# Recurrent decoder step with experts on one core: x delivered transposed, the first projection chunk accumulated row block by row block, norm applied to its results

### What does this kernel compute?

```python
def _rmsnorm(x, g):
    return x * lax.rsqrt(jnp.mean(x * x, axis=-1, keepdims=True) + EPS) * g

xn = _rmsnorm(x, ln1_g)
proj = xn @ w_in                       # (tokens, 1024) @ (1024, 3072)
q, fx, v, g, xr, gr = split(proj)      # six chunks of 512 columns
# xr -> causal convolution of width 4 -> RG-LRU, gated by gelu(gr)
# q, fx, v, g -> HGRN2, 4 heads of 128
x = x + concat(group_a, group_b) @ w_out
x = x + hier_moe(_rmsnorm(x, ln2_g))   # 32 experts, 2 per token
y = _rmsnorm(x, final_g)
```

### What does the change do?

The host lays out the inputs: x transposed (`x_t`, 128 partitions of channels), `w_in` and `w_out` by chunk, the gate weights as full block-diagonal matrices, the router's weights in one array, and all small parameters by channel in one array `small`. The sync engine's queue loads `small`, then `x_t` in four pieces of two row blocks; ScalarE's queue loads the first chunk's weights in four pieces beside it. VectorE multiplies each block by the gain (`XGN`), ScalarE squares it, and VectorE adds the squares. TensorE accumulates three of the four column blocks in six PSUM banks, row block by row block; a product with a matrix of ones gives every partition the mean square of each token; the fourth column block follows in the two banks that were used for it. VectorE multiplies these results by the tokens' scale (`RBC`), and makes `XNT` for the other chunks from `XGN` and `RBC`. The rows of x are loaded after the second chunk's weights.

```diff
         @block.sync
-            sp.dma_start(X[:, 0, :], x_rows(0)).then_inc(s_x[0], 16)
-            for i in range(1, NT):
-                sp.dma_start(X[0:ROWS[i], i, :], x_rows(i)).then_inc(s_x[i], 16)
...
-            for j in range(8):
+            sp.dma_start(PARAM[:], small).then_inc(s_par, 16)
+            for i in range(KD // 2):
+                sp.dma_start(XTR[:, 2 * i:2 * i + 2, :], x_t[:, 2 * i:2 * i + 2, :]).then_inc(s_xt[i], 16)
+            for j in range(1, 8):
                 if j >= 2:
                     sp.wait_ge(s_wc_free, j - 1)
...
+                src = w_in[ORDER[j]] if j < 6 else w_out[j - 6]
+                for half in range(2):
+                    sp.dma_start(WC[:, j % 2, 4 * half:4 * half + 4, :], src[:, 4 * half:4 * half + 4, :]).then_inc(s_wc[j % 2], 16)
                 if j == 1:
...
+                    sp.dma_start(BD[:], gate_w).then_inc(s_bd, 16)
+                    sp.dma_start(WR[:], router_w).then_inc(s_rt, 16)
+                    sp.dma_start(RB[:], router_b.to_broadcast([P, GROUPS + NE])).then_inc(s_rt, 16)
+                    for i in range(NT):
+                        sp.dma_start(X[0:ROWS[i], i, :], x_rows(i)).then_inc(s_x[i], 16)
...
         @block.scalar
+            for i in range(KD // 2):
+                act.dma_start(WC[:, 0, 2 * i:2 * i + 2, :], w_in[ORDER[0], :, 2 * i:2 * i + 2, :]).then_inc(s_w0[i], 16)
...
+            for k in range(KD):
+                if k % 2 == 0:
+                    act.wait_ge(s_xt[k // 2], 16)
+                act.activation(SQ[:, k, :], XTR[:, k, :], ACT.Square).then_inc(s_sq, 1)
+            for hf in range(2):
+                act.wait_ge(s_ms, hf + 1)
+                act.activation(RBC[:, hf * HALF:(hf + 1) * HALF], PS[6 + hf][:, 0:HALF], ACT.Sqrt, scale=1.0 / D,
+                               bias=EPSC[:]).then_inc(s_std, 1)
...
-            for m in range(NH):
-                halves("xr", m, XRt, 3, ACT.Copy)
...
         (VectorE)
-            invert_root(0, 0)
-            dve.wait_ge(s_gain[0], 16)
-            for i in range(NT):
-                if i + 1 < NT:
-                    invert_root(i + 1, i + 1)
-                evac_xt("xt", i, G1)
...
+            dve.wait_ge(s_par, 16)
+            for k in range(KD):
+                if k % 2 == 0:
+                    dve.wait_ge(s_xt[k // 2], 16)
+                dve.tensor_scalar(XGN[:, k, :], XTR[:, k, :], G1[:, k:k + 1], None, ALU.mult).then_inc(s_xgn, 1)
+                if k >= 1:
+                    dve.wait_ge(s_sq, k + 1)
+                    if k >= 2:
+                        dve.wait_ge(s_sum, k - 1)
+                    dve.tensor_tensor(SUM, SQ[:, 0, :] if k == 1 else SUM, SQ[:, k, :], ALU.add).then_inc(s_sum, 1)
...
+            for hf in range(2):
+                dve.wait_ge(s_std, hf + 1)
+                rbc = RBC[:, hf * HALF:(hf + 1) * HALF]
+                dve.reciprocal(rbc, rbc).then_inc(s_rbc, 1)
+
+            def evac_xr(n, bank):
+                m, hf = n // 2, n % 2
+                dve.wait_ge(s_x0, n + 1)
+                if n < 2:
+                    dve.wait_ge(s_rbc, n + 1)
+                dve.tensor_tensor(XRt[:, m, 3 + hf * HALF:3 + (hf + 1) * HALF], PS[bank][:, 0:HALF],
+                                  RBC[:, hf * HALF:(hf + 1) * HALF], ALU.mult).then_inc(s_xr, 1)
+
+            for n in range(6):
+                evac_xr(n, n)
+            for k in range(KD):
+                dve.tensor_tensor(XNT[:, k, :], XGN[:, k, :], RBC, ALU.mult).then_inc(s_xnt, 1)
...
+            for n in (6, 7):
+                evac_xr(n, n)
             dve.wait_ge(s_param, 1)
             for m in range(NH):
-                await_read(dve, ("xr", m, 1))
+                dve.wait_ge(s_xr, 2 * (m + 1))
                 cstep(dve.tensor_scalar(XCt[:, m, 0:SEQ], XRt[:, m, 0:SEQ], PARAM[:, CW + m:CW + m + 1],
                                         PARAM[:, CB + m:CB + m + 1], ALU.mult, ALU.add))
...
         (TensorE)
-            for i in range(NT):
-                pe.wait_ge(s_xs, i + 1)
-                transpose_rows("xt", i, i)
...
+            pe.wait_ge(s_ones, 1)
+            for k in range(KD):
+                pe.wait_ge(s_xgn, k + 1)
+                if k % 2 == 0:
+                    pe.wait_ge(s_w0[k // 2], 16)
+                if k == KD - 2:
+
+                    pe.wait_ge(s_sum, KD - 1)
+                    for hf in range(2):
+                        pe.matmul(PS[6 + hf][:, 0:HALF], ONES[:], SUM[:, hf * HALF:(hf + 1) * HALF], start=True, stop=True).then_inc(s_ms, 1)
+                for n in range(6):
+                    m, hf = n // 2, n % 2
+                    ins = pe.matmul(PS[n][:, 0:HALF], WC[:, 0, k, m * P:(m + 1) * P], XGN[:, k, hf * HALF:(hf + 1) * HALF],
+                                    start=(k == 0), stop=(k == KD - 1))
+                    if k == KD - 1:
+                        ins.then_inc(s_x0, 1)
+            for hf in range(2):
+                pe.wait_ge(s_std, hf + 1)
+                for k in range(KD):
+                    ins = pe.matmul(PS[6 + hf][:, 0:HALF], WC[:, 0, k, 3 * P:4 * P], XGN[:, k, hf * HALF:(hf + 1) * HALF],
+                                    start=(k == 0), stop=(k == KD - 1))
+                ins.then_inc(s_x0, 1)
+            pe.wait_ge(s_x0, 8)
+            pe.sem_inc(s_wc_free, 1)
+            pe.wait_ge(s_xnt, KD)
...
-            for j, name in ((0, "xr"), (1, "fx")):
-                chunk(j)
...
+            chunk(1)
+            for m in range(NH):
+                project("fx", 1, m)
+            chunk_done(("fx", NH - 1, 1))
             chunk(2)
-            pe.wait_ge(s_bd, 16 * 4)
+            pe.wait_ge(s_bd, 16)
```

More of the change, by code:

```diff
@@ L52 @@
 LB, HGG, CW, CB, BX, BA, LAM, H0 = 0, 8, 12, 28, 32, 36, 40, 44
-NPAR = H0 + NS * NH
+HIST = H0 + NS * NH
+GAIN1 = HIST + NS * 3 * NH
+GAIN2 = GAIN1 + KD
+NPAR = GAIN2 + KD
 V_FA, V_FB, V_NFB, V_C, V_NC, V_BX, V_BA, V_HG, V_T0, V_T1, V_T2, V_T3 = range(0, 48, 4)
@@ L64, in rotation @@
     r = []
-    for i in range(NT):
-        r += [("xt", i, 0), ("xt", i, 1)]
-    for name in ("xr", "fx"):
-        for m in range(NH):
-            r += [(name, m, 0), (name, m, 1)]
-            if (name, m) == ("xr", 0):
-                r += [("par", 0), ("par", 1)]
+    for m in range(NH):
+        r += [("fx", m, 0), ("fx", m, 1)]
     for m in range(NH):
@@ L93, with build @@
 ROT = rotation()
-def build(nc, x_prompt, x_sample, state_hgrn, state_rglru, state_conv, lower_bounds, ln1_g, w_in,
-          hgrn_norm_g, conv_w, conv_b, lru_wx, lru_bx, lru_wa, lru_ba, lru_lambda, w_out, ln2_g,
-          router_wg, router_bg, router_we, router_be, exp_w1, exp_w3, exp_w2, final_g,
+def build(nc, x_t, x_prompt, x_sample, state_hgrn, state_conv, small, w_in, gate_w, w_out,
+          router_w, router_b, exp_w1, exp_w3, exp_w2, final_g,
           y_prompt, y_sample, hgrn_p, rglru_p, conv_p, hgrn_s, rglru_s, conv_s):
@@ L133, in build @@
         GY = sb("GY", [P, 2 * NH, TOK])
+        XTR = SLOT1[:, 0:KD * TOK].rearrange("p (k t) -> p k t", k=KD)
         Vt = sb("Vt", [P, CH, 512])
@@ L136, in build @@
         T = sb("T", [P, 2, 6, 512])
+        T_FLAT = T[:, :, :, :].rearrange("p a b t -> p (a b t)")
+        SQ = T_FLAT[:, 0:KD * TOK].rearrange("p (k t) -> p k t", k=KD)
+        SUM = T_FLAT[:, KD * TOK:(KD + 1) * TOK]
+        RBC = T_FLAT[:, (KD + 1) * TOK:(KD + 2) * TOK]
+        XGN = GY[:, :, :]
         TN = T[:, 1, 0:5, :].rearrange("p a t -> p (a t)")[:, 0:NH * TOK].rearrange("p (m t) -> p m t", m=NH)
@@ L151, in build @@
         AC = sb("AC", [P, NH, CH])
-        PROW = sb("PROW", [NPAR, P])
-        CROW = sb("CROW", [NS * 3 * NH, P])
         PARAM = sb("PARAM", [P, NPAR])
-        CVT = sb("CVT", [P, NS * 3 * NH])
+        CVT = PARAM[:, HIST:GAIN1]
         VEC = sb("VEC", [P, 48])
[L157 to L160, removed]
+        G1 = PARAM[:, GAIN1:GAIN2]
+        G2 = PARAM[:, GAIN2:NPAR]
+        BD = sb("BD", [P, 2, NH, P])
+        BDX, BDA = BD[:, 0], BD[:, 1]
         TAIL = BDX[0:11, :, :].rearrange("p m t -> p (m t)")
@@ L186, in over_v @@
             return v.rearrange("p (k a b) -> p k a b", k=shape[1], a=shape[2])
-        WGt = sb("WGt", [P, KD * GROUPS])
-        WEt = sb("WEt", [P, GROUPS, KD * PER_GROUP])
         WR = sb("WR", [P, KD, GROUPS + NE])
@@ L253, in build @@
         s_wc_free = sem("wc_free")
-        s_par = sem("param_rows_in")
-        s_gain = [sem(f"gain{i}_in") for i in (1, 2)]
+        s_xt = [sem(f"x_t_in{i}") for i in range(KD // 2)]
+        s_w0 = [sem(f"first_chunk_in{i}") for i in range(KD // 2)]
+        s_par = sem("params_in")
+        s_sq = sem("x_squared")
+        s_sum = sem("squares_added")
+        s_ones = sem("ones_made")
+        s_xgn = sem("x_gained")
+        s_ms = sem("mean_square_written")
+        s_std = sem("std_ready")
+        s_rbc = sem("rstd_rows_ready")
+        s_x0 = sem("first_products_written")
+        s_xr = sem("xr_ready")
+        s_xnt = sem("xnt_ready")
```

(99 more changed lines are left out.)

### Where does the old version spend its time?

How to read it: one execution, slowest core, us unless ns; L and a number is a source line. 1 busy time by engine, 2 the same in 40 slices (tenths; PEclk the granted TensorE clock), 3 DMA queues, 4 the chain that set the end, 5 groups by cost and what they waited for, 6 DMA issues and landing times. The chain is left out here.

```text
span 623.8 us, 6560 instructions
## 1 busy us (share of the span) xinstructions
PE 510.0 (82%) x2320; PEld 297.0 (48%) x2320; DVE 230.2 (37%) x519; ACT 142.7 (23%) x267; POOL 79.3 (13%) x129
## 2 busy tenths in 40 slices
PE   3999999999999997999935995959595959699700
PEld 3788888547888863454533332323232323233200
DVE  2273112295779757523373111111110202011158
ACT  7201025630343644221110010100000000001223
POOL 4100000010032111100002011111111020301114
PEclk9999999999999997999965997979798998879955
DMA  9503030314046152910095899999999999969373
GB/s 290 184 1 136 0 136 0 136 37 137 0 139 204 33 183 75 390 51 27 34 354 205 355 416 424 419 420 415 422 394 419 416 421 411 420 263 361 114 294 137
DMA packets 33150, 144.62 MB, mean 232 GB/s; under 512 B 6489, under 2 KB 6661, under 8 KB 20320
## 3 DMA queue, kind: packets, MB, share of 16 engines
q1 hardware_dynamic: 22264, 100.57, 41.1%
q10 hardware_dynamic: 3888, 28.31, 11.1%
q0 software_dynamic: 6976, 15.44, 7.5%
HBM read 137.49 MB, written 15.10 MB: 245 GB/s over the span
## 5 line engine op out<-in xcount | busy, mean ns | idle before, releaser
L1389 PE MATMUL ps<-XNT,WC 128*128 128x260 f32 x640 | 145.1, 387 | 1.2 <-PE ps L1389 0.6
L1389 PEld LDWEIGHTS ps<-XNT,WC 128*128 128x128 f32 x640 | 121.9, 192 | 23.5 <-issue 4.0
L1629 PE MATMUL ps<-WC,XRC 128*64 128x512 f32 x128 | 64.6, 663 | 0.9 <-DMA GY<-in_exp_w 0.9
L1629 PE MATMUL ps<-GY,XRC 128*64 128x512 f32 x128 | 64.7, 663 | 0.0
L1616 PE MATMUL ps<-IDENT,T 128*128 128x128 f32 x128 | 24.3, 351 | 48.6 <-DMA T<-xn_rows,GIDX 47.3
L1550 PE MATMUL ps<-WC,GY 128*128 128x512 f32 x128 | 58.9, 613 | 0.8 <-DVE GY L1183 0.3
L1629 PE MATMUL ps<-SLOT,XRC 128*64 128x512 f32 x240 | 58.1, 608 | 0.3 <-DMA SLOT<-in_exp_w 0.3
L1293 DVE TENSOR_TENSOR XRC<-ps,XRC 128x256 f32<-128x256 f32 x16 | 6.8, 425 | 110.7 <-ACT XRC L809 110.7
L809 ACT ACTIVATE XRC<-ps 128x256 f32<-128x256 f32 x16 | 6.1, 384 | 175.4 <-PE ps L1629 175.4
L1288 DVE TENSOR_TENSOR XRC<-ps,G 128x512 f32<-128x512 f32 x32 | 20.6, 686 | 65.4 <-PE ps L1616 65.4
L1616 PEld LDWEIGHTS ps<-IDENT,T 128*128 128x128 f32 x128 | 20.4, 206 | 50.3 <-issue 48.5
(11 more groups left out here) (273 smaller groups left out, 592.6 us busy)
## 6 DMA issues: line engine op xcount, KB each, us to landing
SLOT<-in_exp_w SPq DMA_DIRECT2D x32, 1024.0 KB, 18.0
WC<-in_exp_w SPq DMA_DIRECT2D x18, 1024.0 KB, 8.0
GY<-in_exp_w SPq DMA_DIRECT2D x16, 1024.0 KB, 16.0
WC<-in_exp_w ACTq DMA_DIRECT2D x14, 1024.0 KB, 10.2
SLOT<-in_exp_w ACTq DMA_DIRECT2D x13, 1024.0 KB, 10.1
WC<-in_w_in SPq DMA_DIRECT2D x6, 2048.0 KB, 9.0
WC<-in_w_out SPq DMA_DIRECT2D x2, 2048.0 KB, 7.7
X<-in_x_prompt SPq DMA_DIRECT2D x4, 512.0 KB, 5.0
```

The costliest lines, as they stand in the source:

```text
L1389: ins = pe.matmul(ps[:, 0:HALF], WC[:, j % 2, k, m * P:(m + 1) * P], XNT[:, k, hf * HALF:(hf + 1) * HALF], start=(k == 0), stop=(k == KD - 1))
L1629: ins = pe.matmul(out, XGT[p][:, k, at:at + CAP], weights[two][0][:, :, k, :], start=(k == 0), stop=(k == KD - 1), tile_position=(0, at), ...
```

### How fast was the old version?

| | before |
|---|---|
| median of three runs | 627.36 us (625.47 to 628.27) |
| profiled execution | 625.66 us, span 623.8 us |
| TensorE matmuls, VectorE, ScalarE busy | 82%, 37%, 23% of the span |
| X tile of 512 KB, issue to landing | 5.0 us, median |
| weights of a chunk, 2048 KB, issue to landing | 9.0 us, median |
| DMA from 5 to 15 us | 324 GB/s |

### What did the forecast say?

The program's start was taken to bound the projections: first product at 6 us, eight row blocks 21.3, mean square 0.9, slow start 2, then VectorE 7.6 put the second chunk at 37.8, saving 13.4 of 627.4: 614.0 us, range 609.5 to 618.5.

### What happened to the run time?

Faster: a run takes 1.5% less time than it did.

The changed kernel takes 618.16 us (median of four runs, 616.98 to 619.40); the kernel before, timed beside it, 626.59 us (625.47 to 628.27). The ratio is 0.9851, 95% interval 0.9823 to 0.9880: 9.3 us faster by the ratio.

What follows compares the result with a forecast made beforehand.

Steps and rivals of the forecast that it cites:

- What is saved at the start moves everything behind it: Whole kernel: time saved before the second chunk comes off everything behind it, expert loads included; 627.4 - 13.4 = 614.0 us.
- The first product at 6 us: Start of the first chunk: TensorE's first product waits for one piece of x, one of weights and one scaling; 6 us.
- Two microseconds lost to a slow beginning of TensorE: First row blocks of the first chunk: TensorE begins slow, so about 2 us are lost; last block ends at 30.2 us.
- VectorE's 7.6 us end the chunk: After the last row block: VectorE's six multiplies of 260 columns and eight of 520 take 7.6 us, beside the fourth column block.
- 37.8: Start of the second chunk: predicted at 37.8 us instead of 51.15.
- The rival, TensorE slow for the whole chunk: First chunk: 66 products take 48 instead of 29 us, second chunk at about 57 us, kernel 633 us; chance of slower 0.03.
- the 13.4 us forecast: Saving at the second chunk's start, 37.8 us instead of 51.15, taken off the whole kernel time.

### Why was the prediction right, and what of it was wrong?

**Main cause.** The first product of the chunk no longer waits for the norm. It came at 9.1 us instead of 20.0, the second chunk at 41.5 instead of 51.2, and the kernel took 0.9851 of the time. With the norm put back ahead of the same products, on the same transposed x, the first product came at 24.0 us, the second chunk at 55.2, and the kernel took 633.6 us, 1.0083 of the kernel before. So the transposed layout is what makes the early start possible, and does not gain by itself; on this layout, letting the norm act on the results is worth 13.7 us at the second chunk.

**What is saved at the start moves everything behind it: right for the medians, to about 2 us.** The prediction took every microsecond saved ahead of the second chunk off the whole time. The start of the second chunk and the time moved together in six kernels (us against the kernel before; the last column is the ratio less one, times 627):

| kernel | first product | second chunk | moved | ratio | by the ratio |
|---|---|---|---|---|---|
| before | 20.02 | 51.15 | | | |
| changed | 9.11 | 41.51 | -9.6 | 0.9851 | -9.3 |
| changed, norm ahead of the products | 24.02 | 55.23 | +4.1 | 1.0083 | +5.2 |
| changed, TensorE kept busy before | 9.63 | 39.03 | -12.1 | 0.9799 | -12.6 |
| changed, first pieces halved | 6.87 | 38.46 | -12.7 | 0.9810 | -11.9 |
| before, other layouts only | 19.19 | 47.80 | -3.4 | 0.9916 | -5.3 |
| before, TensorE kept busy before | 21.12 | 53.30 | +2.2 | 1.0050 | +3.1 |

They differ by at most 2 us, with intervals of about 2 us either way. The last row was run on another chip, with the kernel before timed beside it there. In the single traced executions the link is looser: the expert stage, the same work in all seven, took 281.4 to 286.3 us. The kernel with only the other layouts had a lead of 3.4 us at the second chunk and of 4.4 where that stage begins, and none at its end (594.5 us against 594.3); there it is the median of four runs that shows the gain.

**The first product at 6 us: wrong, and the largest miss.** It was put there from the landing time of a 512 KB tile of rows before, 5.0 us. That was a median of four tiles, of which the first, with no other large load ahead of it, took 3.4. The first piece of x, 520 KB, was issued at 1.26 us, behind the parameters, and landed 7.0 us later, usable only at 8.3 us; scaling and hand-over took 0.8 more, and the product came at 9.1. So 2 of the 3.1 us are the landing, and the rest is the time of issue and the scaling, which the 6 us had too small. Eight pieces of x and weights were under way on two queues. With the first piece of each cut to one row block the first product came at 6.87 us and the kernel took 615.1 us, so the size of the first pieces moves this start; of x or of weights, no run tells. The Trainium skill ("DMA: Bandwidth & Descriptors", section "Issuing engines are not separate DMA queues") says that transfers started by different engines end up on the same 16 DMA engines and interleave. By that rule the weights on ScalarE's queue compete with x on the sync engine's; the trace agrees in that the DMA engines were full (share over 0.9 from 3 us on, over 400 GB/s from 6 to 19 us), but no run separated the two queues.

**Two microseconds lost to a slow beginning of TensorE: right in kind, too small.** The first 36 products took 18.95 us; with TensorE kept busy by useless products from 1.75 us on they took 15.95, with the same loads beside them. So 3.0 us were lost, and not to the loads. The Trainium skill ("TensorE: Matmul & The Clock Gate", section "What's actually happening") says that the array's clock is gated by how busy it has been: 1.2 GHz after idling, 2.4 GHz after sustained work. The pace agrees: 6 records in 2 us before 15 us, 11 after. In the first 50 us the granted clock shows both levels only where the kernel before was given useless products: 0.50 (1.2 GHz) after 3.41 us of idling, 1.00 (2.4 GHz) from 27 us on.

**VectorE's 7.6 us end the chunk: wrong, without cost.** The prediction let the second chunk wait for VectorE's scaling of the results and of x, behind the last row block. These took 2.2 and 5.0 us of VectorE, 7.2 together, near the estimate. But they began at 32.5 us, 1.7 us before the sixth bank was through at 34.2, and ended at 39.5 us, 1.7 us before TensorE's last products of the chunk. TensorE's own work ends it: start at 9.1, 66 products of 0.438 us, 3.2 us of slow beginning and 0.3 us of hand-over make 41.5 us, where the prediction had 37.8: 3.1 us of later start and 1.2 us of slower beginning, less 0.6. The reciprocals weren't in the sum at all: 3.42 us for two of 260 columns, hidden behind TensorE's last two row blocks.

**The rival, TensorE slow for the whole chunk: did not happen.** The prediction's way to a slower kernel, 633 us, was that TensorE, fed in pieces, stays at the pace of its early transposes. Its sum doesn't close: a start at 6 us and 48 us of products end at 54 us, not at the 57 us it names, which would make 630 us. Fed row block by row block TensorE had no gap, since a block's bytes came faster than its six products: the pace doubled at 15 us and stayed.

**The sum.** 614.0 us predicted, 618.2 measured. Of these 4.2 us, 3.7 stand already at the second chunk; the rest is within the spread of the runs. The measured time lies 0.3 us inside the upper end of the range (618.5), and two of the four runs lie above it: the direction and the mechanism held, but of the 13.4 us forecast 9.3 came, about 70%.

**Not foreseen: the other layouts alone gain.** The prediction gave the parameters' new layout nothing. With x and the norm as before and only the other inputs laid out the kernel took 0.9916 of the time (median of four); in its trace the second chunk started 3.4 us earlier, 0.8 of it by an earlier first product, 1.8 by quicker first products, the rest mostly by the two parameter transposes that went. What makes the first products quicker there is not shown. These gains can't be added to the others: in the changed kernel the first products are slow again.

### What carries over to other kernels?

A per-token scale commutes with a projection: start the accumulation on raw blocks as they land, and scale the results; but check that nothing else re-creates the wait, as the same layout with the norm ahead was slower than row loads with transposes. If a stage starts with loads, the size of the first piece and the pace of a TensorE that has been idle are terms of the sum of their own (here 2.2 and 3.0 us). Useless products gave 2.5 us here where real ones followed without a gap, and made the kernel 0.5% slower where a gap of 3.4 us followed the first eight transposes.

### What did the runs show of the hardware that was not expected?

- The granted clock stood at 1.00 in the first 15 us of the changed kernel although six records, not eleven, fell into 2 us. In the first 50 us only the kernel before with useless products showed 0.50, after its pace had risen and TensorE had stood idle. In these starts the count of records told the pace, and the clock column did not.
- A load of 4 KB held the transposes of the kernel before: VectorE waited 4.3 us for the gain vector, issued at 3.12 us behind five loads of x, and ScalarE's scaling of the second tile waited 0.9 us for VectorE. From the list of waits (engine, output, line, released by: us in total, times, longest):

```profile
DVE RSTD L891 <- DMA G<-in_ln_g: 4.3, 1, 4.3
```

- A VectorE reciprocal of 260 fp32 columns took 1.7 us (3.42 us for two), where the multiply of 260 columns from PSUM took 0.37 (2.22 us for six).
